# Output projection: attention tiles first, gated tiles last; key columns by ScalarE; probability transposes one unit earlier

### What is the reference?

```python
x = LN(alpha*x + 0.5*SwiGLU(x; first))
q, k, v, bg, cg, h = split(x @ w_in)
a = attention(q, k, v)             # window 128, 8 heads on 2 key heads, sinks, relative bias
c = causal_conv3(cg * h)           # depthwise, width 3
x = LN(alpha*x + concat([a, bg*c]) @ w_out)
x = LN(alpha*x + 0.5*SwiGLU(x; second))
```

### Which lines change?

`WO_UNITS` puts the attention's tiles 0 to 3 into the first two WO units and the gated tiles 4 to 7 into the last two; the weights are packed in the same order. The first WO unit waits for `att_lo`, the third for `gated_lo(1)`, the last for `gated_lo(2)` as before. `prob_transposes` moves from behind unit 7 to behind unit 6 and `attended` from behind `gate_transposes(0)` to ahead of unit 8. The copy of the key columns goes from GpSimd to ScalarE, behind `k_t`. On ScalarE the copies of `p_t` and `ps_t` move ahead of `conv_input(1)`, and `gate_out(1)` and `gated_part(0)` behind the attention's high halves and one `weight_hi`. On VectorE the copy of `p_t` moves ahead of a `weight_lo`, and `gate(0)` and a `weight_lo` behind the attention's low halves.

```diff
-WO_UNITS = ((4, 5), (0, 1), (2, 3), (6, 7))
+WO_UNITS = ((0, 1), (2, 3), (4, 5), (6, 7))
...
             project(6)
+            prob_transposes()
             project(7)
             conv_transposes(1)
-            prob_transposes()
+            attended()
             project(8)
             gate_transposes(0)
-            attended()
             for u, tiles in enumerate(WO_UNITS):
                 if u == 0:
-                    pe.wait_ge(pt_dve, 1)
-                    pe.wait_ge(gated_lo, 1)
+                    pe.wait_ge(att_lo, 3)
                 if u == 1:
                     gate_transposes(1)
-                    pe.wait_ge(att_lo, 3)
+                if u == 2:
+                    pe.wait_ge(gated_lo, 1)
...
             act.wait_ge(kv_scaled, 1)
-            for t, (dst, done) in enumerate(((k_t, k_sum), (v_t, v_sum))):
-                nc.scalar.activation(dst[:, :], kv_s[:, t, 0:T1], ACT.Identity, bias=kv_s[:, t, T1 + 1:T1 + 2]).then_inc(done, 1)
+            nc.scalar.activation(k_t[:, :], kv_s[:, 0, 0:T1], ACT.Identity, bias=kv_s[:, 0, T1 + 1:T1 + 2]).then_inc(k_sum, 1)
+            nc.scalar.activation(kc_all[:, WINDOW:S_KEYS], kv_s[:, 0, KEYS:T1], ACT.Identity, bias=kv_s[:, 0, T1 + 1:T1 + 2]
+                                 ).then_inc(kc_done, 1)
+            nc.scalar.activation(v_t[:, :], kv_s[:, 1, 0:T1], ACT.Identity, bias=kv_s[:, 1, T1 + 1:T1 + 2]).then_inc(v_sum, 1)
...
             weight_hi(U_WI + 6 + AHEAD)
-            conv_input(1)
-            weight_hi(U_BG + AHEAD)
-            gate_out(0)
             act.wait_ge(pt_done, 1)
             nc.scalar.activation(p_t[:, 0, :], bank[:, PT_OLD, :], ACT.Copy).then_inc(pt_act, 1)
...
+            conv_input(1)
+            weight_hi(U_BG + AHEAD)
+            gate_out(0)
-            gate_out(1)
-            gated_part(0)
             for g in range(N_KV):
                 act.wait_ge(att_done, g + 1)
...
             weight_hi(U_BG + 1 + AHEAD)
+            gate_out(1)
+            gated_part(0)
             weight_hi(U_WO + AHEAD)
...
             weight_lo(U_WI + 5 + AHEAD)
-            weight_lo(U_WI + 6 + AHEAD)
             dve.wait_ge(pt_done, 1)
             nc.vector.tensor_copy(p_t[0:OWN_P, 1, :], bank[0:OWN_P, PT_OWN, :]).then_inc(pt_dve, 1)
-            weight_lo(U_BG + AHEAD)
+            weight_lo(U_WI + 6 + AHEAD)
-            gate(0)
             for g in range(N_KV):
                 dve.wait_ge(att_hi, g + 1)
...
             last.then_inc(att_lo, 1)
+            weight_lo(U_BG + AHEAD)
+            gate(0)
             weight_lo(U_BG + 1 + AHEAD)
...
-            pool.wait_ge(k_sum, 1)
-            nc.gpsimd.tensor_copy(kc_all[:, WINDOW:S_KEYS], k_t[:, KEYS:T1]).then_inc(kc_done, 1)
```

More of the change, by code:

```diff
@@ L1030, in _ @@
             weight_hi(U_WI + 6 + AHEAD)
+            act.wait_ge(pt_done, 1)
+            nc.scalar.activation(p_t[:, 0, :], bank[:, PT_OLD, :], ACT.Copy).then_inc(pt_act, 1)
+            act.wait_ge(pt_done, 2)
+            nc.scalar.activation(ps_t[:, 0, :], bank[:, PT_S, 0:SR], ACT.Copy)
+            nc.scalar.activation(ps_t[0:DEC_SEQ, 1, :], bank[0:DEC_SEQ, PT_S, SR:2 * SR], ACT.Copy).then_inc(pt_act, 1)
             conv_input(1)
@@ L1039, in _ @@
             gate_out(0)
[L1040 to L1044, removed]
             def residual_high(L):
```

### What did one profiled run look like?

One profiled execution on the slowest core, in us unless ns is written; L12 is line 12 of the kernel. 1 busy time (PEld: TensorE's weight loads), 2 busy tenths in 40 slices (PEclk: granted clock), 3 DMA queues, 4 the chain that ended last, 5 costly groups with the idle time before them and its releaser, 6 DMA issues.

```text
span 337.0 us, 5428 instructions; the slowest of 8 cores (330.5 to 337.0 us)
## 1 busy us (share of the span) xinstructions
PE 318.9 (95%) x2161; PEld 294.5 (87%) x2161; DVE 257.5 (76%) x332; ACT 217.6 (65%) x327; POOL 34.3 (10%) x41
## 2 busy tenths in 40 slices
PE   6899999999999999999999798799999999999990
PEld 6799999999999999999999696469988888888870
DVE  2669977777779775766779886768999888888834
ACT  3668766456656555654759784857987767777720
POOL 0000000000002000110121259901000000000000
PEclk9699899999999999999999899599988999999996
DMA  7999999999439999996604869492799999997101
GB/s 170 341 336 343 322 310 311 347 336 252 139 93 316 343 347 314 344 321 222 237 2 143 286 213 315 169 329 88 284 329 334 336 329 341 339 331 277 41 0 33
DMA packets 16209, 86.48 MB, mean 257 GB/s; under 512 B 2596, under 2 KB 5100, under 8 KB 6260
## 3 DMA queue, kind: packets, MB, share of 16 engines
q1 hardware_dynamic: 16184, 86.14, 76.4%
HBM read 84.98 MB, written 1.15 MB: 256 GB/s over the span
## 4 chain that ended last, share of the span: by engine, by line
PE 88%; DVE 4%; DMA 2%; issue 2%; ACT 1%; POOL 1%; SPq 0%; DVEq 0%; ACTq 0%
PE banks L523 31%; PE banks L525 14%; PE banks L529 13%; PE banks L531 13%; PE banks L530 12%; DMA x_res<-in_x_t 2%; POOL kc_all L1531 1%; PE banks L614 1%; ACT w_hi L857 1%; DVE w_lo L1140 1%; DVE x_lo L1430 0%; DVE x_t L1437 0%; DVE z_rows L1487 0%; DVE z_rows L1482 0%; PE banks L811 0%
## 5 line engine op out<-in xcount | busy, mean ns | idle before, releaser
L1140 DVE TENSOR_TENSOR w_lo<-w_raw,w_hi 128x1024 fp32r<-128x1024 f32 x154 | 184.5, 1230 | 29.4 <-ACT w_hi L857 28.2
L857 ACT ACTIVATE w_hi<-w_raw 128x1024 fp32r<-128x1024 f32 x154 | 156.1, 1051 | 32.7 <-PE banks L525 17.5
L523 PE MATMUL banks<-x_split,w_hi 128*128 128x392 f32 (+1 forms) x368 | 113.3, 378 | 3.2 <-DVE x_split L1198 2.9
L525 PE MATMUL banks<-x_split,w_lo 128*128 128x196 f32 (+1 forms) x368 | 95.2, 259 | 0.0
L523 PEld LDWEIGHTS banks<-x_split,w_hi 128*128 128x128 f32 x368 | 72.3, 196 | 4.5 <-DVE x_split L1198 3.4
L525 PEld LDWEIGHTS banks<-x_split,w_lo 128*128 128x128 f32 x368 | 73.8, 200 | 0.0
L529 PE MATMUL banks<-w_hi,x_hi 128*68 128x256 f32 (+1 forms) x240 | 69.0, 287 | 0.5 <-DVE x_lo L1294 0.2
L531 PE MATMUL banks<-w_hi,x_lo 128*68 128x256 f32 (+1 forms) x240 | 68.1, 284 | 0.0
L530 PE MATMUL banks<-w_lo,x_hi 128*68 128x256 f32 (+1 forms) x240 | 68.1, 284 | 0.0
L523 PE MATMUL banks<-h_hl,w_hi 128*128 128x392 f32 x176 | 51.4, 364 | 0.0
L525 PE MATMUL banks<-h_hl,w_lo 128*128 128x196 f32 x176 | 44.5, 253 | 0.0
(11 more groups left out here) (190 smaller groups left out, 265.6 us busy)
## 6 DMA issues: line engine op xcount, KB each, us to landing
w_raw<-in_weights SPq DMA_DIRECT2D x77, 1024.0 KB, 13.7
w_raw<-in_weights SPq DMA_DIRECT2D x8, 256.0 KB, 7.7
x_res<-in_x_t SPq DMA_DIRECT2D x4, 196.0 KB, 6.1
norm_rows<-in_last_norm SPq DMA_DIRECT2D x1, 544.0 KB
bias_dram<-bias_row SPq DMA_DIRECT2D x1, 512.0 KB
bias<-bias_dram SPq DMA_DIRECT2D x4, 96.0 KB
out_y<-z_rows SPq DMA_DIRECT2D x2, 136.0 KB
out_u<-u_sb SPq DMA_DIRECT2D x1, 144.0 KB
```

The source lines that it names most:

```text
L523: nc.tensor.matmul(out[:, 0:2 * w], part(w_hi, n, at), both, start=start, stop=False)
L525: return nc.tensor.matmul(out[:, 0:w], part(w_lo, n, at), hi, start=False, stop=stop)
L857: nc.scalar.activation(w_hi[:, n % SLOTS, at], raw(n)[:, at], ACT.Copy).then_inc(hi_ready, 1)
L1140: nc.vector.tensor_tensor(w_lo[:, n % SLOTS, at], raw(n)[:, at], w_hi[:, n % SLOTS, at].bitcast(F32), ALU.subtract).then_inc(lo_dve, 1)
```

### What were the times without the change?

| what | us |
|---|---|
| median of the runs | 336.91 (336.64 to 337.18, 2 runs) |
| profiled execution, its own time | 338.98 |
| its span on the slowest core (core 5) | 337.0 |
| spans of the other cores | 330.5 to 335.0 |
| TensorE busy in the span | 318.9 (95%) |
| TensorE's share of the chain that ended last | 88% |
| VectorE, ScalarE, GpSimd busy | 257.5, 217.6, 34.3 |

### What did the forecast say?

TensorE's gaps were taken to bound the kernel. PE 7.4 us ahead, 4.9 left after waiting at the last WO unit, less 2.3 for the clock: 336.9 - 2.6 = 334.3 us, own range 333.0 to 335.5 (chance 0.48).

### Faster or slower?

New time over old: 0.992, so faster.

The changed kernel takes 334.55 us (median of 26 runs) against 337.18 (25 runs of the kernel before beside them): ratio 0.992, 95% interval 0.9901 to 0.9938. Measured again where the kernel before takes 334.69 us, it gave 0.9927, 0.9913 to 0.994 (experiment e9). The forecast was 334.3. Ratios here leave disturbed runs out; e1 and e5, with one undisturbed run each, stand as medians of all their runs and without an interval.

A forecast was written before the change was run, and what follows sets the result against it.

The forecast's parts named there:

- Part 1, key columns: Sample score: POOL's wait goes; of 3.2 us, 1.5 arrive at unit 6 behind a new 1.7 us gap; on core 4 nothing.
- Part 2, transposes: Probability transposes one unit earlier: reciprocal 1.4 us earlier, attention products start at 201.7, unit 8 ends at 207.7.
- part 4: Gated tiles last: POOL, shut out by DVE, delays gate(1); PE waits 2.6 us at the last WO unit, keeping 4.9 of 7.4.
- the rivals: Four other outcomes: 329.5 us (chance 0.12), full clock 332.0 (0.15), POOL locked out 336.6 (0.17), slower 338.5 (0.08).
- Part 3: Attention tiles first: WO unit 0 starts at 207.8 instead of 212.57 without a gap; PE is 7.4 us ahead.
- The first rival: POOL gets one operation per DVE operation everywhere, so the last WO unit waits for nothing: whole 7.4 us, 329.5 us; chance 0.12.
- Part 5, the clock: Last WO unit: clock falls to 0.50 after the gap, 5.1 us instead of 2.77, 2.3 lost (bounds 0 and 2.9).
- The sum: Whole kernel: net 4.9 - 2.3 = 2.6 us, taken from 336.9 to give 334.3 us.
- gap A: Kernel before, ahead of the sample score: PE waits 1.62 us on core 5 for POOL's copy of four key columns.

The follow-up runs named there:

- e9: The changed kernel itself, unchanged, measured again on another chip: 332.14 us, ratio 0.9927 to the kernel before.
- e1: The kernel before with only the copy of the key columns moved from GpSimd to ScalarE: 350.13 us against 351.07.
- e5: The kernel before with thirteen filler matmuls on TensorE in the gap ahead of the first WO unit: 350.2 us against 351.72.
- e10: The changed kernel with TensorE's probability transposes and attention products back where they stood: 330.88 us, ratio 0.9885 to the kernel before.
- e8: The changed kernel with seven VectorE w_lo halves reading PSUM instead of w_hi, leaving one SBUF input: profiled execution 344.97 us.
- e6: The changed kernel with the four convolutions made by VectorE instead of GpSimd: ratio 0.9849 to the kernel before.
- e4: The changed kernel with eleven filler matmuls on TensorE in the gap ahead of the last WO unit: ratio 0.9903 to the kernel before.
- e12: The changed kernel with convolutions on VectorE, the second pair and gate(1) ahead of the next stage's first w_lo half: 327.93 us, ratio 0.9811.

### Why the prediction came out as it did

*Part 1, key columns.* Right on PE: the gap goes, a gap of 1.57 (forecast 1.7) stands ahead of unit 6, and ACT spends 0.18 more (from one start to the next) against the 0.15 taken. Timeline of ACT on core 4 after:

```profile
187.13 0.28 ACT L999 ACTIVATE kc_all<-kv_s 128x4 f32<-128x4 f32 x1
187.31 0.44 ACT L1001 ACTIVATE v_t<-kv_s 128x196 f32<-128x196 f32 x1
```

Wrong was "On core 4 nothing of it arrives". I followed PE alone there; e1 shows 0.87, by way of DVE's wait for the exponentials.

*Part 2, transposes.* The times hold: attention products at +13.3, forecast 201.7 - 188.56 = +13.1. What the part is worth I never asked, since part 4 already had PE waiting at the last unit for something that the transposes do not speed up. e10 shows that the move costs 1.3 us: what PE gains becomes idle time ahead of gate 1's unit, and the fall of the clock comes behind that wait instead of ahead of it. None of the rivals had this.

*Part 3.* WO 0 at +19.4 without a gap (forecast +19.2); the residual rows end at +29.0 (forecast +28.7).

*Part 4, POOL shut out.* Right in place and cause, and near in size: gate 0 at +21.1 (forecast +20.6 to +21.3), gate 1 waiting for POOL, a gap of 2.59 (forecast 2.6), last unit at +31.6 (forecast +31.3, and 0.2 past the range +30.7 to +31.4). e8 and e6 show the cause in two ways. The first rival, one operation of POOL for each of DVE everywhere, falls. Of the three multiplies that took 8.38 on core 4 after, these are the first two:

```profile
194.88 2.40 POOL L1539 TENSOR_SCALAR taps<-u_sb,coef 128x70 f32<-128x70 f32 x1 [18.26 <-ACT u_sb L1015]
...
197.26 5.57 POOL L1539 TENSOR_SCALAR taps<-u_sb,coef 128x70 f32<-128x70 f32 x1
```

The first ended while DVE made a subtraction with one input in PSUM:

```profile
196.94 0.41 DVE L1329 TENSOR_TENSOR u_rows<-banks,gate_rows 70x256 f32<-70x256 f32 x1
```

The second sat until DVE paused at 202.48, through four halves of `w_lo` and a copy out of PSUM (0.67). Under the four halves from 209.34 on, though, POOL got about one operation for each of DVE's: 1.01 and 1.20 for the two additions. What tells the two series apart no run shows. The Trainium skill, SBUF — State Buffer, section "Who interferes with whom", has a DVE instruction with two SBUF inputs contend with a POOL instruction that reads SBUF, and e8 agrees: with one such input the three multiplies take 1.33. The Trainium skill there calls the port pair that the two share an exclusive lock; held for one DVE instruction at a time, that fits the 1.01 and 1.20, and not the 5.57 or the 7.84 before.

*Part 5, the clock.* This step failed as I put it: "the likeliest is the same for the last unit", all eight cores, 2.3 lost. Three of eight kept the clock, and the five that fell lost 1.6 (4.37 less 2.77), since part of the unit still ran, or ran again, at 1.00: on core 4 the first five of its twelve matmuls start 0.23 to 0.28 us apart (the fifth at 219.86), those behind them 0.40 to 0.43. As the slowest core sets the time, that some kept it gains nothing. The term was mis-sized from one core: I took the price from core 5 before, where the first WO unit took 5.16 us, as long as on any core; on cores 0 to 2 before it took 4.15 to 4.36, a loss of 1.4 to 1.6.

*The sum.* On the slowest cores 36.20 - 31.61 = 4.6 instead of 4.9 for the start of the last unit, less 1.6 instead of 2.3: 3.0 instead of 2.6. The medians moved by 2.6. That this is less than 3.0 fits the profiled execution before, which had its longest stage on core 5 (core 4's went from 41.96 to 40.13, by 1.8 only), but how the other executions compare no trace shows. So the errors of 0.3 and 0.7 partly cancelled, and that 334.3 lies 0.25 from 334.55 is partly luck. The new order of the tiles, with the lists of ACT and DVE that go with it, was not run alone. e10 lies 3.81 us below its kernel before, and less 0.8 to 0.9 for the keys that would leave some 2.9, an estimate.

### What carries over to other kernels?

Before counting the gain of a step that is moved earlier, find the next wait on that engine and ask whether what it waits for moves too; if not, the gain is only a longer wait. Ask also where the clock falls, not only whether: ahead of the wait that ends last, as in e10, the fall only shortened that wait; behind it, as in e9, it added up to 1.5 us. A small instruction on GpSimd beside back-to-back VectorE instructions with two SBUF inputs does not take its own time: additions of 0.31 and 0.33 us took 1.01 and 1.20, and a multiply of 0.44 took up to 7.84. On VectorE itself it was cheaper here. Follow what a removed wait frees on every engine, not only on the one that bounds the kernel. And read the price of a wait on all cores, not on the slowest alone.

### What did the runs show of the hardware that was not expected?

After the same gap of 2.56 to 2.59 us five cores of eight fell to 0.50 in one execution of the changed kernel (1, 3, 4, 5, 6) and three in another (1, 5, 7); I have no row that tells the two kinds apart, and this stays open. So it was with gap A before: after 1.61 to 1.65 us cores 0, 1, 2 and 5 fell and the other four did not. After the gap of 1.53 to 1.59 us ahead of unit 6 none of the sixteen fell, and yet after the 0.85 us ahead of WO 0 in e10 five of eight did. So the length of the idle time alone does not tell whether the clock falls. On the second chip a clock of 0.81 stood on cores 4 to 7 in e4 and in e6 from 218 to 226 us, though PE had not been idle for more than 0.5 us since unit 6; in e12, on the fourth chip, PE was as busy and all eight cores were at 1.00 from 190 to 226 us. The kernel alone does not make that difference: the changed kernel stood at 0.81 in its first execution (core 4, 242 to 252 us), and in e9, the same kernel, no core had a stretch at 0.81. Whether it goes with the chip or with the execution these runs do not say.
